# Norm sums added on GpSimd ahead of one matmul, rotations for two tiles, and other places of totals, in a hybrid decoder trunk

## The diff under test

The sum of squares of 39 norms (all of the MLP, those of tiles 2 and 3 of the cross-attention, those of the mix in the second layer, one ahead for the second sequence, and the final ones but for the last tile) is added over the 8 chunks by GpSimd, in seven `tensor_tensor` additions with a float32 accumulator; the last addition writes bf16 into the first chunk's place, and `total` is then one matmul. Items of `total` and `normal` are set at other places. Rotations take two tiles (1024 positions) in each instruction. The inner norm's gain comes by a DMA for each layer, its factor 1 - lambda_init goes into the constants of the squares, and `o_weigh` may come a slot later. The matrix of ones for the cross-attention's totals is left out: the matrix of 1/1024 is used, and ScalarE scales by 1024.

```diff
+def summed_ahead(name):
+    s, l, what, t = name
+    if what == "x":
+        return t > 1
+    if what == "mix":
+        return l > 0 or (s > 0 and t == 0)
+    return what == "ffn" or t < NT - 1
...
+    def sums(name, ks=range(KC)):
+        if summed_ahead(name):
+            p.add("sums", name, ks)
... schedule, cross-attention
             squares(nm("x", 0))
             kv(0)
+            gemm("mix", (s, l, 0, 2), base + W_MIX, False, 4, 8)
+            gemm("mix", (s, l, 1, 2), base + W_MIX + 1, False, 4, 8)
             kv(1)
             squares(nm("x", 1))
-            mix2(0)
             total(nm("x", 0), 4, 8)
+            gemm("mix", (s, l, 0, 3), base + W_MIX, True, 4, 8)
+            gemm("mix", (s, l, 1, 3), base + W_MIX + 1, True, 4, 8)
+            normal(nm("x", 0), range(0, 4))
...
                 squares(nm("x", 2), range(2 * hh, 2 * hh + 2))
                 vwo(hh)
+                if hh:
+                    sums(nm("x", 2), range(2 * hh - 2, 2 * hh))
             for c in range(8):
-                if c == 0:
-                    total(nm("x", 2), 4, 8)
                 xout(0, c)
                 if c == 0:
                     xtotal(1, 3)
+                    sums(nm("x", 2), range(6, 8))
+                if c == 2:
+                    total(nm("x", 2), 4, 8)
...
                         squares(nm("ffn", t - 2))
                     if hh == 2:
                         total(nm("ffn", t - 2), 4, 8)
+                    xout(t - 1, 2 * hh)
+                    if hh < 2:
+                        sums(nm("ffn", t - 2), range(4 * hh, 4 * hh + 4))
...
             squares(nm("ffn", 2))
...
-                if c == 4:
+                if c == 1:
+                    sums(nm("ffn", 2))
+                if c == 7:
                     total(nm("ffn", 2))
... schedule, MLP
+                    if blk == 0 and n == 1:
+                        sums(nm("ffn", 3))
-                    if blk == 0 and n == 5:
+                    if blk == 0 and n == 6:
                         total(nm("ffn", 3))
... schedule, last block of the MLP
                 if t:
                     squares(nx(t - 1))
+                between = nx(t - 1) if t else x0
                 for ci in range(8):
                     p.add("f2_last", (s, l, 3, ci, t), p.ring())
-                    if t and ci == 4:
-                        total(nx(t - 1))
-                    if t and ci > 5:
-                        normal(nx(t - 1), range(2 * ci - 12, 2 * ci - 10))
+                    if between and ci == 0:
+                        sums(between)
+                    if between and ci == 4:
+                        total(between)
+                    if between and 4 <= ci < 8:
+                        normal(between, range(2 * ci - 8, 2 * ci - 6))
... schedule, attention
-                blocks.append((slot + 2, 1.2, ("o_weigh", b)))
+                blocks.append((slot + 3, 1.2, ("o_weigh", b)))
... GpSimd's program
+                elif kind == "sums":
+                    name, ks = a
+                    s, l, what, t = name
+                    sq = lambda k: bX[:, k, cols(scratch(name))]
+                    if what == "x":
+                        w.wait_ge(*mult.of(("conv_c", (s, l, 3, NT - 1))))
+                    if what == "fin" or ahead(name):
+                        w.wait_ge(*angle.of((min(s + 1, NSEQ - 1) if what == "fin" else s, NT - 1, "turns")))
+                    for k in ks:
+                        if k:
+                            w.wait_ge(*squared.of((name, k)))
+                            if k > 1:
+                                w.wait_ge(*summed.of((name, k - 1)))
+                            else:
+                                w.wait_ge(*summed.now())
+                            p.tensor_tensor(out=sq(0) if k == KC - 1 else acc, in0=acc if k > 1 else sq(0), in1=sq(k), op=ALU.add) \
+                                .then_inc(*summed.at((name, k)))
... TensorE's program
-                    for k in range(KC):
-                        w.wait_ge(*squared.of((name, k)))
-                        mm = t_.matmul(out, lhsT=onesD[:], rhs=bX[:, k, cols(scratch(name))], start=(k == 0), stop=(k == KC - 1))
+                    if summed_ahead(name):
+                        w.wait_ge(*summed.of((name, KC - 1)))
+                        mm = t_.matmul(out, lhsT=onesD[:], rhs=bX[:, 0, cols(scratch(name))], start=True, stop=True)
+                    else:
+                        for k in range(KC):
+                            w.wait_ge(*squared.of((name, k)))
+                            mm = t_.matmul(out, lhsT=onesD[:], rhs=bX[:, k, cols(scratch(name))], start=(k == 0), stop=(k == KC - 1))
... VectorE's program
-                    step(v.stream_shuffle(out=e2.bitcast(F32)[:, :], in_=bA.bitcast(F32)[:, hh + 4 * which, t * 256:(t + 1) * 256], mask=TURN))
-                    v.tensor_tensor(out=e2[:], in0=e2[:], in1=ropeS[:, cols(t)], op=ALU.mult)
-                    step(v.tensor_tensor(out=x, in0=x, in1=ropeC[:, cols(t)], op=ALU.mult))
+                    step(v.stream_shuffle(out=e2.bitcast(F32)[:, :], in_=bA.bitcast(F32)[:, hh + 4 * which, tp * TC:(tp + 1) * TC], mask=TURN))
+                    v.tensor_tensor(out=e2[:], in0=e2[:], in1=ropeS[:, both], op=ALU.mult)
+                    step(v.tensor_tensor(out=x, in0=x, in1=ropeC[:, both], op=ALU.mult))
                     v.tensor_tensor(out=x, in0=x, in1=e2[:], op=ALU.add).then_inc(*roped.at(key))
```

More of the change, by code:

```diff
@@ L162, in schedule @@
                 for n, (kind, key, c) in enumerate(groups):
[L163 to L167, removed]
+                    if first and t + 1 < NT:
+                        if n == 0:
+                            squares(nm("mix", t + 1))
+                        if n == 2:
+                            total(nm("mix", t + 1))
+                            normal(nm("mix", t + 1), range(KC))
+                    if l == 0 and s:
+                        if t == 0 and n == 1:
+                            total(nm("mix", 1))
+                            normal(nm("mix", 1), range(KC))
+                        if t == 0 and n == 3:
                             total((s - 1, DEPTH - 1, "fin", 3))
[L169 to L172, removed]
                             normal((s - 1, DEPTH - 1, "fin", 3), range(KC))
+                        if t < 2 and n == 5:
+                            squares(nm("mix", t + 2))
+                        if t in (1, 2) and n == 2:
+                            total(nm("mix", t + 1))
+                            normal(nm("mix", t + 1), range(KC))
                     if first and t == 1 and n == 3:
@@ L179, in schedule @@
                         p.add("sines", 0, range(NT))
[L180 to L185, removed]
+                    if l and t == 0 and n == 0:
+                        sums(nm("mix", 3))
+                    if l and t == 0 and n == 4:
+                        total(nm("mix", 3))
+                        normal(nm("mix", 3), range(KC))
                     gemm(kind, key, c, t == NT - 1)
-                    if kind == "qk":
-                        owed.append(key)
-                    if n in (1, 3, 5) and t > (2 if first else 0) and (t == 3 or n < 5):
+                    if kind == "qk" and t % 2:
+                        owed.append(key[:4] + (t // 2,))
+                    if n in (1, 3) and t > (2 if first else 1):
                         turn(1)
@@ L211, in schedule @@
                 turn(1)
+                if n == 9:
+                    p.add("scores", s, l, 0)
+                    p.add("scores", s, l, 1)
             turn(8)
@@ L251, in filler @@
                 gemm(kind, key, c, last, bank=7)
-                if kind == "qk":
-                    turns.append((slot + 1, 1.9, ("rope",) + key))
+                if kind == "qk" and key[4] % 2:
+                    turns.append((slot + 1, 2.8, ("rope",) + key[:4] + (key[4] // 2,)))
                 if kind == "conv_u":
@@ L276, in schedule @@
                     p.add("scores", s, l, u + 3)
-                if slot and fill[slot - 1][0] == "conv_u":
-                    p.add("tap", fill[slot - 1][1])
-                free = min(free + 2.9, 3.5) - (0.0 if fill[slot][0] in ("qk", "conv_h") else 0.7) - (1.0 if LAST[u] or LAST[u + 1] else 0.0)
+                free = min(free + 3.1, 3.6) - (0.0 if fill[slot][0] in ("qk", "conv_h") else 0.7) - (1.0 if LAST[u] or LAST[u + 1] else 0.0)
                 if FIRST[u]:
@@ L295, in schedule @@
                     block_end(slot, u + 1)
+                if slot and fill[slot - 1][0] == "conv_u":
+                    p.add("tap", fill[slot - 1][1])
                 if n_conv <= slot < n_conv + 4:
@@ L366, in schedule @@
             xtotal(0, 0)
-            mix2(5)
+            mix2(6)
             kv(7)
@@ L389, in schedule @@
                     xtotal(1, 3)
+                    sums(nm("x", 2), range(6, 8))
+                if c == 2:
+                    total(nm("x", 2), 4, 8)
```

(57 more changed lines are left out.)

47 lines of the change are left out of this document (21 added, 26 removed).

## The computation

```python
def rms_norm(x, g, eps=NORM_EPS):
    xf = x.astype(jnp.float32)
    y = xf * lax.rsqrt(jnp.mean(xf * xf, axis=-1, keepdims=True) + eps)
    return (y * g.astype(jnp.float32)).astype(x.dtype)
...
    for l in range(DEPTH):                      # D_MODEL 1024, SEQ 2048, DEPTH 2
        xn = rms_norm(h, norm_mix_g[l])
        proj = xn @ w_in[l]                     # q, k, v, b_gate, c_gate, hc
...
        q = apply_partial_rotary(q, cos, sin)
        k = apply_partial_rotary(k, cos, sin)
...
        attn_out = diff_attention(q, k, v, lam, subln_g[l], lambda_init)
        conv_out = short_gated_conv(b_gate, c_gate, hc, conv_w[l])
        h = h + jnp.concatenate([attn_out, conv_out], -1) @ w_mix_out[l]
        h = h + cross_attention(rms_norm(h, norm_x_g[l]), memn, w_xq[l], w_xkv[l], w_xo[l])
        f = jnp.square(jax.nn.relu(rms_norm(h, norm_ffn_g[l]) @ w_ff1[l]))
        h = h + f @ w_ff2[l]
    return rms_norm(h, final_g)
```

## The kernel as it stood

| | before |
|---|---|
| time, median of 3 runs (lowest to highest) | 4042.54 us (3990.59 to 4166.38) |
| the profiled execution's own time | 3998.63 us |
| its span (slowest core) | 3997.6 us |
| TensorE (PE) busy | 3824.6 us, 96% |
| VectorE (DVE) busy | 1999.8 us, 50% |
| ScalarE (ACT) busy | 1588.0 us, 40% |
| GpSimd (POOL) busy | 459.3 us, 11% |
| matmuls | 23008 |

### Its profile

One profiled execution on the slowest core, in us unless ns is written; L12 is line 12 of the kernel. 1 busy time (PEld: TensorE's weight loads), 2 busy tenths in 40 slices (PEclk: granted clock), 3 DMA queues, 4 the chain that ended last, 5 costly groups with the idle time before them and its releaser, 6 DMA issues.

```text
span 3997.6 us, 65209 instructions; the slowest of 8 cores (3964.5 to 3997.6 us)
## 1 busy us (share of the span) xinstructions
PE 3824.6 (96%) x23008; PEld 1911.3 (48%) x23008; DVE 1999.8 (50%) x4282; ACT 1588.0 (40%) x2398; POOL 459.3 (11%) x872
## 2 busy tenths in 40 slices
PE   7998999999999999999999999999999999999998
PEld 4454444444645544444455554444446545444443
DVE  5664454444466445444556644544445664453445
ACT  4664441112366444111356644411134664431113
POOL 0212100000022200001001220000101122000010
PEclk9999999999999999999999999999999999999999
DMA  6115403223111530223341153122311126112232
GB/s 137 28 24 75 79 2 44 39 38 48 22 28 29 95 58 14 50 52 50 89 134 28 31 95 51 17 38 40 56 22 28 26 43 95 34 22 38 40 56 85
DMA packets 138648, 197.59 MB, mean 49 GB/s; under 512 B 46048, under 2 KB 50144, under 8 KB 138336
## 3 DMA queue, kind: packets, MB, share of 16 engines
q0 software_dynamic: 78336, 142.64, 23.6%
q1 hardware_dynamic: 59424, 49.74, 4.5%
q10 hardware_dynamic: 576, 1.05, 0.1%
HBM read 310.82 MB, written 16.78 MB: 82 GB/s over the span
## 4 chain that ended last, share of the span: by engine, by line
PE 83%; DVE 8%; issue 3%; DMA 3%; ACT 2%; POOL 1%; DVEq 0%; ACTq 0%; SPq 0%; POOLq 0%
PE pp L728 53%; PE pp L852 6%; PE pp L871 6%; PE pp L893 5%; PE pp L788 4%; PE pp L749 2%; PE pp L739 2%; PE pp L767 2%; DVE obw L1238 1%; POOL small L690 1%; PE pp L814 1%; DVE bX L1149 1%; DMA wb<-wst 1%; DMA bA<-obw 1%; ACT E L1020 1%
## 5 line engine op out<-in xcount | busy, mean ns | idle before, releaser
L728 PE MATMUL pp<-bX,wb 128*128 128x512 bf16 x6656 | 1494.6, 381 | 50.7 <-DVE U L1168 31.6
L728 PEld LDWEIGHTS pp<-bX,wb 128*128 128x128 bf16 x6656 | 641.1, 98 | 802.0 <-issue 83.3
L1248 DVE TENSOR_TENSOR hT<-pp,hT 128x512 f32<-128x512 f32 x768 | 525.9, 690 | 770.5 <-PE pp L728 596.6
L728 PE MATMUL pp<-bA,wb 128*128 128x512 bf16 x3584 | 798.9, 380 | 29.0 <-DMA bA<-obw 11.6
L1090 ACT ACTIVATE E<-pp 128x512 f32<-128x512 f32 x512 | 305.4, 597 | 1239.0 <-PE pp L728 1236.0
L1020 ACT ACTIVATE E<-pp 128x1024 bf16<-128x1024 f32 (+1 forms) x576 | 530.8, 974 | 210.3 <-PE pp L767 209.9
L1273 DVE TENSOR_TENSOR bA<-E 128x512 bf16<-128x512 f32 x512 | 353.7, 692 | 510.0 <-ACT E L1090 510.0
L659 POOL DMA_DIRECT2D wb<-wst x512 | 274.0, 536 | 2746.4 <-PE pp L728 1945.7
L728 PEld LDWEIGHTS pp<-bA,wb 128*128 128x128 bf16 x3584 | 347.6, 98 | 442.2 <-issue 36.3
L788 PE MATMUL pp<-bV,E 128*128 128x129 bf16 x4352 | 345.0, 223 | 16.7 <-DVE Ost L1198 11.9
L788 PEld LDWEIGHTS pp<-bV,E 128*128 128x128 bf16 x4352 | 274.3, 99 | 181.4 <-issue 119.0
(11 more groups left out here) (105 smaller groups left out, 2517.6 us busy)
## 6 DMA issues: line engine op xcount, KB each, us to landing
wb<-wst POOLq DMA_DIRECT2D x512, 256.0 KB, 4.2
outT<-hT SPq DMA_DIRECT2D x64, 256.0 KB, 3.1
hT<-xT SPq DMA_DIRECT2D x60, 256.0 KB, 7.2
bC<-wst POOLq DMA_DIRECT2D x32, 256.0 KB, 7.8
bX<-memT SPq DMA_DIRECT2D x4, 1024.0 KB, 7.8
U<-pos SPq DMA_DIRECT2D x8, 256.0 KB, 11.2
bV<-xT SPq DMA_DIRECT2D x8, 256.0 KB, 5.8
hT<-xT ACTq DMA_DIRECT2D x4, 256.0 KB, 9.6
```

The lines of the kernel that those rows point to most:

```text
L728: mm = t_.matmul(out, lhsT=wt[:, k, :], rhs=rhs(k), start=(k == 0), stop=(k == KC - 1))
L1248: v.tensor_tensor(out=hcol(ci, t), in0=ps[b], in1=hcol(ci, t), op=ALU.add).then_inc(*added.at((kind, key)))
```

## Forecast, written ahead of the run

TensorE was taken to bound the kernel, busy 3824.6 of 3997.6 us. 59 us of matmuls plus 12 us of waits, less 3 us for longer VectorE pieces, made about 68 us less: forecast 3935 us, range 3900 to 4000 us.

## On the chip

Run time stayed within half a per cent, down by 0.47%.

| | before | after |
|---|---|---|
| undisturbed executions | 3985.58, 3986.11, 3990.59, 4042.54 us | 3966.93, 3969.64, 3969.96 us |
| ratio of these, with its 95% interval | 1 | 0.9953 (0.9931 to 0.9976) |
| span, median of the cores of die 0 and die 1 | 3979.7, 3975.1 us | 3963.9, 3961.5 us |
| mean granted TensorE clock, both dies | 0.994 | 0.988 |
| matmuls | 23008 | 22735 |

The change made the kernel 0.5% faster, about 19 us by the medians (3988.4 and 3969.6 us), which is less than a third of the forecast's 68 us.

A forecast was written before the change was run, and what follows sets the result against it.

The forecast's parts named there:

- Matmuls removed, 59 us: On TensorE, 7 of 8 matmuls leave each of 39 totals: 273 of 128x512 at 0.216 us, 59 us less.
- almost one for one: At the kernel's end: work taken off TensorE, the bounding engine, leaves the end earlier by nearly the same time.
- GpSimd's additions: 273 additions on GpSimd for the totals, estimated at 0.8 to 1.3 us each for 512 columns with two operands.
- the chain of seven: GpSimd's additions for one total: 6 to 9 us, against 8.6 us in the last MLP block; some 13 totals near the edge.
- Waits of the totals, 12 us back: TensorE's totals wait 18.9 us for ScalarE's squares; moved later, they should give back about 12 us.
- Longer pieces on VectorE, 3 us: Rotations for two tiles can lengthen TensorE's waits at two convolution places (31.6 and 16.6 us); 3 us taken as cost.
- The rival: A GpSimd addition takes about 3 us, 12 us lost at 13 totals, end near 4100 us; slower by over 2%: chance 0.08.

## Review

### Why the prediction was wrong

**The main cause of the measured outcome.** The change took 273 matmuls off TensorE, priced at 59 us and worth 39, and put 273 additions on GpSimd, which slow VectorE down beside them and cost 53 us: the kernel without the additions took 3915 us, the changed one 3967 to 3970 us. Kept on TensorE, with everything else of the change in place, the sums gave 3955 us. So the move of the sums brought nothing. What made the change 0.5% faster than the 3988 us before was its other part: the attention took 37 us less, which needs the one slot more between GpSimd's roots and VectorE's reading of them, and a new order of weights at the begin of the cross-attention took 16 us back. The forecast had no term for either, nor for VectorE's slowdown. That 3969 us still lies between the 3900 and 4000 us of the forecast is partly luck: the 37 us gained in the attention, for which it had no term, offset a good part of what the additions cost. Its own sum was also loose by some 4 us, as 68 us less than the profiled 3998.6 us is 3930 and not 3935 us.

**Matmuls removed, 59 us.** The forecast counted 273 at 0.216 us. The count is exact (23008 to 22735). The price nearly holds where little else is in the way: the last MLP blocks should have lost 19.7 us and lost 15.7. With neither additions nor these matmuls the kernel was only 39 us faster than with the matmuls and no additions (3916 against 3955 us), so even free additions would not have brought the whole term. The step "almost one for one" gave two thirds here.

**GpSimd's additions: the step that failed.** The forecast took 0.8 to 1.3 us for one and asked only whether the chain of seven ends before its total. Alone one took 1.15 us, and 1.42 us as a median over all those that follow the first; TensorE waited for the sums for 9.7 us in all, so that part was sound. The step that failed is that it priced the additions by their own length alone, and so at nothing: it had no term for what they do to VectorE, and an addition on GpSimd makes VectorE's instructions slower. A normal (VectorE's product of the residual, the gain and the norm's root) reads two tensors from SBUF; with no addition beside it it took 745 ns, under one 1597 ns, and the mean over 376 went from 745 to 953 ns, which is 78 us more on VectorE. In the cross-attention VectorE then frees TensorE's banks late and delivers the normals late, and TensorE waits (2.8 us at a time, in the trace). That late sums are not the cause was shown by additions whose results nothing reads: the kernel took 3960 to 3964 us, against 3914 to 3918 us without them. That it is VectorE, and not the weight loads that GpSimd issues behind the additions, is shown by TensorE's waits: for normals and residual additions, in the three largest places, 48 us with additions, 50 us with unused ones and 18 us with none; for the loads of the folded weights 27, 25 and 20 us.

The Trainium skill states this in "SBUF — State Buffer", section "SBUF: two separate sides": a pair of ports is shared by VectorE and GpSimd as an exclusive lock, and a VectorE instruction with two SBUF inputs takes it against a GpSimd instruction that reads SBUF. The trace agrees on which instructions are slowed: with two SBUF inputs 745 to 1597 ns, with one input from PSUM 690 and 683 ns. Four normals beside four additions took 6.33 us, 1.58 us for a pair, where 0.745 + 1.15 us in turn would be 1.90 us: the two engines mostly take turns, but a part of each instruction still overlaps with the other. For the addition itself the Trainium skill, "GPSIMD Engine Reference", section 3.1, has 2.6 cycles for each element; at the 1.2 GHz of that section this makes an estimate of 1.11 us for 512 elements, and the trace has 1.15 us.

**Waits of the totals, 12 us back.** The forecast expected the later places of the totals to take away most of 18.9 us of TensorE's waits for ScalarE's squares. This missed in its sign: they are 26.0 us after, and 9.7 us of waits for GpSimd's sums come on top. 13 us lie in the first 33 us of the kernel and 11 us at the joint of the two sequences (4 us before), and ScalarE's own waits for loads of the residual went from 16.3 to 34.4 us; moving totals elsewhere doesn't reach the first part.

**Longer pieces on VectorE, 3 us.** The forecast read TensorE's waits for the convolution's product (31.6 us before) as a danger. They fell to 10.1 us, because VectorE no longer stood waiting for GpSimd's root of the attention's inner norm: 86.3 us before, 13.9 us after. The later place of its reader was in the change's description, and the forecast gave it no term. With that place alone put back one slot the kernel took 4038 us, 70 us more, VectorE waited 79.0 us for the root again and TensorE 31.7 us for the product.

**The order of weights and the clock.** The forecast had no term for the new order at the begin of the cross-attention. With that order alone undone the kernel took 3945 to 3956 us (ratio to before 0.9909), and TensorE's wait for weight loads there fell from 27.4 to 3.4 us. Nor had it one for the clock: mean 0.994 before and 0.988 after, 24 us more withheld, in pieces such as the 3.25 us behind a wait of 3.98 us. In the kernel with that reading one slot earlier the attention got 72 us longer by 45 us of idle time and 31 us of clock: there a new wait was paid some 1.6 times.

**The rival** of the forecast, additions of 3 us and 4100 us in all, did not occur: an addition took 1.15 to 1.42 us, and GpSimd's work hurt by another way than its length.

### What to carry to other kernels

Before work is moved to GpSimd, look at what VectorE does in the same stretch: instructions with two SBUF operands beside GpSimd's elementwise work took twice as long here, those with an operand in PSUM were not slowed. Moving 24 of the 39 sums back, those of the cross-attention and MLP norms, most of them where VectorE frees TensorE's banks, was some 18 us faster with 168 matmuls more. And as each engine works in its fixed order, one slot of distance between a small GpSimd result and its reader on VectorE was worth 70 us in this kernel, more than all removed matmuls at their price of 59 us.

### What the runs showed of the hardware

- VectorE's `scalar_tensor_tensor` of 128x512 with two float32 inputs in SBUF: 745 ns alone, 1597 ns under a GpSimd addition that reads SBUF; GpSimd's addition 1.15 us alone, 1.42 us as a median in the kernel. Four squares of the MLP (`relu` times itself, both inputs in SBUF) took 1641 ns in the same way, where the others took 692 ns. ScalarE's squares took 621 ns without and 616 ns under an addition.
- One wait of 3.98 us on TensorE was followed by 15 matmuls of 256 columns in 3.25 us, at a mean granted clock of 0.54, where 16 take 1.91 us at 1.00. With VectorE's reading of the roots one slot earlier, the attention of all four layers took 72 us longer and TensorE's idle time in it rose by only 45 us; the clock withheld there went from 7 to 38 us.
